# One block for both FFN stages of an encoder layer

## What was changed

`ffn_up` and `ffn_down` become one function, `ffn`, with one program block. Its tensors of the down stage are still laid over those of the up stage, and PSUM is declared as two quads of banks that both stages use. The first four chunks of P1 (`FIRST`) go through two early slots (`EARLY`) in the places of `raw`, `b_hi[:, 0]` and `b_lo[:, 0]`, with tokens and weights both in the slot; all later chunks go through the rings as before. The sample's chunks 0 to 3 load whole rows of `w_down`, since the first four left halves were not kept. In the first up step the products and the work on ScalarE and VectorE stand in another order. A tensor of 24 floats a partition is held at the far end of the on-chip memory, so that all tensors placed from that end start 96 bytes lower.

```diff
+    RAWS, RING, EARLY, FIRST = 4, 3, 2, 4
...
+        x_quad = b.ps("fd_xps", [P, 4, PW])
+        y_quad = b.ps("fd_yps", [P, 4, PW])
+        x_ps, y_ps, w_ps, v_ps = (x_quad[:, i] for i in range(4))
+        up, z_ps = y_quad[:, 0:3].rearrange("p a n -> p (a n)"), y_quad[:, 3]
+        early_hi, early_lo = (t[:, 0].rearrange("p k g n -> p (k g n)").rearrange("p (s n) -> p s n", s=EARLY)
+                              for t in (b_hi, b_lo))
+        early_raw = raw.rearrange("p k g n -> p (k g n)").rearrange("p (s j n) -> p s j n", s=EARLY, j=2)
...
             if name == "P1":
-                got.append((wd[:, k, 0:PW], w_down[k * P:(k + 1) * P, 0:PW]))
+                got.append((dst[:, 1] if n < FIRST else wd[:, k, 0:PW], w_down[k * P:(k + 1) * P, 0:PW]))
             if name == "S":
-                cols = slice(PW, D) if k < HF else slice(0, D)
+                cols = slice(PW if FIRST <= k < HF else 0, D)
...
         @block.sync
             def load(n):
-                if n >= RAWS:
+                if n < EARLY:
+                    sp.wait_ge(t_split, NF)
+                elif n < FIRST:
+                    sp.wait_ge(lo_done, n - EARLY + 1)
+                elif n >= FIRST + RAWS:
                     sp.wait_ge(lo_done, n - RAWS + 1)
...
-            for n in range(N):
+            load_up(1)
+            for i in range(NF - 1):
+                if i + 2 < NF:
+                    load_up(i + 2)
+                store_act(i)
+            for n in range(FIRST):
                 load(n)
-                if n == 3:
+            sp.wait_ge(product["P3"], NF)
+            for n in range(FIRST, N):
+                load(n)
+                if n == FIRST + 1:
+                    store_act(NF - 1)
+                if n == FIRST + RAWS:
+                    sp.wait_ge(stored, 16 * NF)
                     load_x1("P2")
                     load_x1("S")
...
         @block.scalar
             def high(n):
...
+                if n < EARLY:
+                    act.wait_ge(product["P3"], NF - 1)
+                    act.wait_ge(product["SU"], NF - 1)
+                elif n < FIRST or n >= FIRST + RING:
+                    act.wait_ge(*slot_freed(n))
+                else:
+                    act.wait_ge(product["P3"], NF)
...
             for g in range(2):
                 first_weights_high(g)
-            act.wait_ge(zeroed, 6)
+            token_sums_high("S3")
             copy_p1(0)
             weight_sums_high(0)
+            act.wait_ge(zeroed, 6)
             copy_sample_gate(0)
-            for name in ("S3", "S4"):
-                token_sums_high(name)
-            copy_sample_up(0)
+            token_sums_high("S4")
+            weights_high(1)
             copy_u2(0)
             copy_u3(0)
-            weights_high(1)
+            copy_sample_up(0)
             weight_sums_high(1)
...
                 if i + 1 < NF:
                     weights_high(i + 1)
+                else:
+                    for n in range(EARLY):
+                        high(n)
...
         @block.vector
             dve.wait_ge(const_loaded, 32)
-            gate_b(0)
-            up_b(0)
             weights_low(1)
             weight_sums(1)
+            gate_b(0)
+            up_b(0)
...
                     weight_sums(i + 1)
+                else:
+                    for n in range(EARLY):
+                        low(n)
...
-            finish(NF - 1)
+            up_a(NF - 1)
+            conv_up(NF - 1, 0)
+            conv_up(NF - 1, 1)
+            low(EARLY)
+            conv_up(NF - 1, 2)
+            low(EARLY + 1)
+            multiply(NF - 1)
...
         @block.tensor
             p1(0)
             p2(0)
             sample_gate(0)
             p4(0)
-            sample_up(0)
             p6(0)
-            p7(0)
             p5(0)
+            p7(0)
+            sample_up(0)
             p3(0)
...
                 for t in range(4):
+                    if n == 0:
+                        pe.wait_ge((copied["U3"], block_done["GA"], block_done["GB"], copied["SU"])[t], NF)
...
+    right_end.enter_context(nc.sbuf_tensor("right_end", [P, 24], FP32, side="right"))
```

More of the change, by code:

```diff
@@ L2212, in _, with ffn @@
             turn(NT - 1)
-def ffn_up(nc, hi, lo, turned, first_up, w_up, conv_w, conv_b, act_t):
+def ffn(nc, hi, lo, h_held, turned, first_up, w_up, conv_w, conv_b, act_t, w_down, x1_dram, out):
     GAP = SEQ + 1
@@ L2230, in ffn_up @@
     A_COLS, B_COLS, S_COLS = slice(1, 1 + PW), slice(1 + PW, 1 + 2 * PW), slice(GAP + 1, GAP + 1 + DEC)
+    HF = NF // 2
+    RAWS, RING, EARLY, FIRST = 4, 3, 2, 4
+    SAMPLE_COLS = slice(SEQ + 1, SEQ + 1 + DEC)
+    ORDER = (("P1", HF), ("S", NF), ("P5", HF), ("P6", HF), ("P2", HF), ("P7", HF), ("P3", HF), ("P4", HF))
     with ExitStack() as ctx:
         b = Bufs(nc, ctx)
-        s_lo = ctx.enter_context(nc.sbuf_tensor("ff_slo", [P, TP, KC, P], F32R, side="right"))
-        raw = b.sb("ff_raw", [P, KC, 2, P])
@@ L2235, in ffn_up @@
[L2235 to L2245, removed]
@@ L2246, in ffn_up, with sb @@
-        u2_sb = b.sb("ff_u2", [P, PW])
-        u3_sb = p1_sb
-        up = b.ps("ff_up", [P, 3 * PW])
-        x_ps, y_ps, w_ps, z_ps, v_ps = (b.ps(f"ff_{n}ps", [P, PW]) for n in "xywzv")
+        up_held = ExitStack()
+        def sb(name, shape, dt=FP32, side="left"):
+            tensor = up_held.enter_context(nc.sbuf_tensor(name, shape, dt, side=side))
+            return tensor[tuple(slice(None) for _ in shape)]
+        hi, lo = hi[:, :, :], lo[:, :, :]
+        s_lo = sb("ff_slo", [P, TP, KC, P], F32R, "right")
@@ new lines, in ffn @@
+        raw = sb("ff_raw", [P, KC, 2, P])
+        s_hi = sb("ff_shi", [P, 2, HALF, PW], F32R)
+        t_hi = sb("ff_thi", [P, KC, 2, P], F32R)
+        t_lo = sb("ff_tlo", [P, KC, 2, P], F32R)
+        b_hi = sb("ff_bhi", [P, 2, KC, 2, P], F32R)
+        b_lo = sb("ff_blo", [P, 2, KC, 2, P], F32R)
+        taps = sb("ff_taps", [P, 2 * NF, 3])
+        bias = sb("ff_bias", [P, 2 * NF])
+        pad_g = sb("ff_padg", [P, PAD])
+        pad_u = sb("ff_padu", [P, PAD])
+        gate = sb("ff_gate", [P, PAD])
@@ new lines, in ffn @@
+        p1_sb = sb("ff_p1", [P, PW])
+        u2_sb = sb("ff_u2", [P, PW])
+        u3_sb = p1_sb
+        up_held.close()
+        h_held.close()
+        wd = b.sb("fd_w", [P, NF, D])
+        c_lo = b.sb("fd_lo", [P, RING, 3 * PW], F32R)
+        sums = b.sb("fd_sums", [P, HF, PW])
+        p5 = b.sb("fd_p5", [P, 4, PW])
+        u2p5 = b.sb("fd_u2p5", [P, 4, PW])
+        p1x = b.sb("fd_p1x", [P, 4, PW])
+        x1b = b.sb("fd_x1", [P, 2, 4, PW])
+        c_hi, d_raw = (ctx.enter_context(nc.sbuf_tensor(n, shape, dt, side="right")) for n, shape, dt in (
+            ("fd_hi", [P, RING, 3 * PW], F32R), ("fd_raw", [P, RAWS, 2, PW], FP32)))
@@ L2258, in ffn_up @@
         gated, acted, stored = b.sem("ff_gated"), b.sem("ff_acted"), b.sem("ff_stored")
+        early_loaded, loaded = b.sems("fd_e", EARLY), b.sems("fd_l", RAWS)
+        x1_loaded = b.sems("fd_x1l", 2)
+        added, hi_done, lo_done, multiplied = b.sem("fd_add"), b.sem("fd_hid"), b.sem("fd_lod"), b.sem("fd_mm")
+        done = {n: b.sem(f"fd_{n}") for n, _ in ORDER}
+        taken = {n: b.sem(f"fd_t{n}") for n, _ in ORDER}
+        p5_x1, u2p5_x1 = b.sem("fd_p5x"), b.sem("fd_u2x")
+        out_stored = b.sem("fd_stored")
         block = b.block()
@@ L2299, in ffn_up, with raw_of, split_of @@
         TERMS = ((0, 0), (0, 1), (1, 0))
+        steps = [(name, k) for name, count in ORDER for k in range(count)]
+        last_step = {}
+        for n, (name, _) in enumerate(steps):
+            last_step[name] = n
+        N = len(steps)
+        def raw_of(n):
+            return early_raw[:, n % EARLY] if n < FIRST else d_raw[:, (n - FIRST) % RAWS]
+        def split_of(part, n):
+            if n < FIRST:
+                return (early_hi, early_lo)[part][:, n % EARLY]
+            return (c_hi, c_lo)[part][:, (n - FIRST) % RING]
@@ new lines, in loads @@
+        def loads(n):
+            name, k = steps[n]
+            a = act_t
+            dst = raw_of(n)
+            tokens = {"P1": [(k, TA)], "P2": [(HF + k, TA)], "P3": [(HF + k, TA)], "P4": [(HF + k, TB)],
+                      "P5": [(k, TB), (HF + k, TB)], "P6": [(k, TA)], "P7": [(k, TA), (k, TB)], "S": [(k, SAMPLE_COLS)]}[name]
+            got = [(dst[:, j, 0:cols.stop - cols.start], a[f][:, cols]) for j, (f, cols) in enumerate(tokens)]
+            if name == "P1":
+                got.append((dst[:, 1] if n < FIRST else wd[:, k, 0:PW], w_down[k * P:(k + 1) * P, 0:PW]))
+            if name == "S":
+                cols = slice(PW if FIRST <= k < HF else 0, D)
+                got.append((wd[:, k, cols], w_down[k * P:(k + 1) * P, cols]))
+            return got
@@ new lines, in loaded_after, with multiplied_after, slot_freed @@
+        def loaded_after(n):
+            if n < FIRST:
+                return early_loaded[n % EARLY], 32 * (n // EARLY + 1)
```

(239 more changed lines are left out.)

212 lines of the change are left out of this document (removed).

## The computation

```python
x = x + mix @ w_out
u = dwconv_centred(rms_norm(x, norm2_w) @ w_ffn_up, ffn_conv_w, ffn_conv_b)   # width-3 convolution along the tokens
gate, up = u[..., :D_FF], u[..., D_FF:]
return x + (jax.nn.silu(gate) * up) @ w_ffn_down
```

## The kernel as it stood

| | us |
|---|---|
| median of 3 runs (2077.67 to 2082.72) | 2078.49 |
| the profiled execution | 2083.04 |
| its span | 2080.9 |
| TensorE matmul busy | 1946.4 |
| VectorE busy | 1409.4 |
| ScalarE busy | 728.3 |

### Profiler output for the unedited kernel

How to read it: one execution, slowest core, us unless ns; L and a number is a source line. 1 busy time by engine, 2 the same in 40 slices (tenths; PEclk the granted TensorE clock), 3 DMA queues, 4 the chain that set the end, 5 groups by cost and what they waited for, 6 DMA issues and landing times. The chain is left out here.

```text
span 2080.9 us, 28237 instructions
## 1 busy us (share of the span) xinstructions
PE 1946.4 (94%) x10246; PEld 1664.3 (80%) x10246; DVE 1409.4 (68%) x1991; ACT 728.3 (35%) x1384; POOL 226.6 (11%) x248
## 2 busy tenths in 40 slices
PE   4999999999786999987999979999999999699998
PEld 3787888878686899976888867888888888588887
DVE  6664678555665788866232678778877777467976
ACT  5111122121575666743001343223332222244443
POOL 2000286430233010000000000000000000000000
PEclk7999999999767999988999989999999999899999
DMA  5423323223454111133521212222222221466463
GB/s 168 126 83 91 115 92 117 103 78 118 163 165 170 39 41 64 71 110 131 202 81 49 97 54 66 66 66 66 66 66 70 78 71 46 165 208 219 125 189 102
DMA packets 138537, 218.42 MB, mean 105 GB/s; under 512 B 11536, under 2 KB 73776, under 8 KB 137136
## 3 DMA queue, kind: packets, MB, share of 16 engines
q1 hardware_dynamic: 109168, 173.40, 26.2%
q10 hardware_dynamic: 29248, 43.41, 5.9%
HBM read 159.53 MB, written 57.24 MB: 104 GB/s over the span
## 5 line engine op out<-in xcount | busy, mean ns | idle before, releaser
L656 PE MATMUL pj_bank<-pj_whi,act_hi 128*128 128x512 f32 x400 | 159.6, 399 | 0.0
L656 PE MATMUL pj_bank<-pj_whi,act_lo 128*128 128x512 f32 x400 | 156.0, 390 | 0.0
L656 PE MATMUL pj_bank<-pj_wlo,act_hi 128*128 128x512 f32 x400 | 155.7, 389 | 0.0
L1090 ACT ACTIVATE at_pr<-at_sm,at_nm 128x385 f32<-128x385 f32 (+1 forms) x160 | 91.9, 574 | 71.6 <-DVE at_nm L1160 55.7
L1225 PEld LDWEIGHTS at_ops<-at_v,at_pt 128*128 128x128 f32 x832 | 112.2, 192 | 2.4 <-DVE at_pt L1143 2.0
L1225 PE MATMUL at_ops<-at_v,at_pt 128*128 128x64 f32 (+1 forms) x832 | 111.4, 266 | 1.0 <-DVE at_pt L1143 0.9
L1160 DVE CUSTOM_DVE_ANT_0 at_sm<-at_sps,at_mask,at_nsink 128x384 f32<-128x384 f32 (+1 forms) x160 | 90.0, 563 | 27.7 <-PE at_sps L1241 13.5
L2556 PE MATMUL ff_vps<-h_hi,ff_blo 128*128 128x256 f32 x352 | 99.4, 282 | 0.0
L2556 PE MATMUL ff_vps<-h_lo,ff_bhi 128*128 128x256 f32 x352 | 99.3, 282 | 0.0
L2556 PE MATMUL ff_vps<-h_hi,ff_bhi 128*128 128x256 f32 x352 | 99.3, 282 | 0.0
L2823 ACT ACTIVATE fd_hi<-fd_raw 128x512 fp32r<-128x512 f32 (+1 forms) x77 | 44.0, 571 | 129.4 <-PE fd_yps L2916 56.1
(11 more groups left out here) (356 smaller groups left out, 5560.8 us busy)
## 6 DMA issues: line engine op xcount, KB each, us to landing
fd_raw<-scratch_act SPq DMA_DIRECT2D x99, 256.0 KB, 2.8
ff_raw<-w_up SPq DMA_DIRECT2D x42, 512.0 KB, 4.7
pj_raw<-w_in SPq DMA_DIRECT2D x28, 512.0 KB, 3.6
scratch_act<-ff_gate SPq DMA_DIRECT2D x22, 640.5 KB, 3.2
sf_rows<-scratch_acs_rows SPq DMA_DIRECT2D x10, 1024.0 KB, 7.7
wo_raw<-w_out SPq DMA_DIRECT2D x16, 512.0 KB, 3.7
scratch_proj<-hd_pieces ACTq DMA_DIRECT2D x30, 256.0 KB, 2.1
n_x<-tokens SPq DMA_DIRECT2D x14, 512.0 KB, 4.2
```

The costliest lines, as they stand in the source:

```text
L656: m = nc.tensor.matmul(out, left(a, k), right(c, k), start=(k == 0 and i == 0), stop=(k == KC - 1 and i == 2))
L1090: nc.scalar.activation(pr[:, h % 4, 0:w], sm[:, h, 0:w], ACT.Exp, bias=nm[:, s, h:h + 1], scale=-1.0, accum_out=rowsum[:, s, h:h + 1]).the ...
```

## On the chip

Faster: a run takes 1.2% less time than it did.

The kernel takes 2055.89 us (median of 4 runs, 2052.67 to 2058.08) against 2079.31 us for the kernel before (2077.67 to 2082.72): a ratio of 0.9883, 95% interval 0.9862 to 0.9904, that is 23.4 us less. The span of the profiled execution fell from 2080.9 to 2050.9 us, TensorE's busy time from 1946.4 to 1931.3 us, and the mean granted clock rose from 0.957 to 0.964. The profiled pair lies 30.0 us apart, more than the medians: 6.5 us of that are there before the first up product, whose start varied from 1221.2 to 1227.7 us over the eight executions of this study (with and without the change).

What follows compares the result with a forecast made beforehand. TensorE was taken to bound the kernel from the second up step to the last down product, so only its idle stretches could be won: 16.4 + 2.6 + 3.4 - 1.5 = 20.9 us, from 2078.5 to 2057.5 us, range 2053 to 2065.

Steps and rivals of the forecast that it cites:

- TensorE's wait between the stages goes, 16.4 us: Between the FFN stages: early loading and splitting of four P1 chunks removes nearly all of TensorE's 16.4 us wait.
- The first down product no longer runs slowly after the pause, 2.6 us: First P1 product: its 132 matmuls took 32.48 us against 29.92 us later; without the pause the 2.6 us should go.
- a stall in the handover, 1.5 us: Handover to the down stage: splitting reused early slots and loads delayed by the last store cost 1.5 us in all.
- the splits of the reused slots: Handover: two ScalarE copies of 0.57 us and two VectorE subtractions of 0.80 us, 2.7 us against a 2.72 us step.
- the delayed loads: Handover: the last store also delays some loads; no size of its own, within the 1.5 us in all.
- The waits of the first up steps go, 3.4 us: First up steps: new order and earlier splits fill waits of 2.6 us (split weight sums) and 0.8 us (block sum).
- The shift of the far-end tensors: VectorE's far-end accesses twice as slow: x_prompt additions 19.5 us more, as many again elsewhere, about 2096 us; slower 0.03.

## Afterwards

### Why the prediction was right, and what it left out

The forecast was 2057.5 us, a gain of 21 us; measured were 2055.9 us and 23.4 us. **The main cause is the gap between the FFN stages: TensorE stood still for 16.4 us and now does not stand still at all.** Loaded after the last up product and split after VectorE's tail, the same first chunks made TensorE wait 8.5 us again, and the kernel took 2064.1 us. So this gain is half that the store and the load no longer stand in the path (one block), half that the splits go ahead of 7 us of VectorE work (the early slots). The boundary of the two blocks as such, from the landing of the last store to the first load behind it, was 0.4 us.

- *TensorE's wait between the stages goes, 16.4 us: right.* From the last up product to the first down matmul it was 16.6 us, and is 0.
- *The first down product no longer runs slowly after the pause, 2.6 us: right, but given back.* It no longer starts at the lower clock. In the kernel before that clock cost 2.1 of the 2.6 us: its first ten matmuls took 4.35 us, and ten take 2.27 us later.
- *Against it a stall in the handover, 1.5 us: right in kind, too small, and the wrong part was priced.* It is 2.4 us, so the first down product takes 32.43 us after the change as it took 32.48 us before. The estimate worked out the splits of the reused slots and named the delayed loads only beside them. Those loads are nearly all of it: chunks 6 and 9 stood in the one queue behind the wait for the last activation and behind 2 MB of x1, and with the store two chunks later and x1 four chunks later that product took 30.07 us. The splits fit: two copies in 1.15 us and two subtractions in 1.29 us, 2.4 us a chunk where the prediction had 2.7 us, since the mean of 0.80 us that it took for a subtraction also counts some of twice the size.
- *The waits of the first up steps go, 3.4 us: right in kind, too small.* A third wait of 0.7 us was left out, and each wait costs a restart besides. With the old order put back the three waits and their restarts cost 4.9 us (the kernel 2061.7 us); from the kernel before to the changed one the two steps became 5.0 us shorter, beside the 0.4 us that the shift of the far-end tensors gave them.
- *The shift of the far-end tensors: the wrong sign.* The prediction named it only as the strongest way to be slower, through VectorE: twice the 19.5 us of the additions into x_prompt. Those took 19.5 us again. It is TensorE that the shift helps: an up step takes 24.84 us in place of 25.04 us. Added alone to the kernel before, it made that kernel 0.4% faster (2073.7 against 2080.9 us), which its trace puts at 5.7 us; taken out of the changed kernel, it cost 10 us, since that kernel reads one operand of nearly every down matmul from the far end.
- *The end of the program: not seen.* The kernel clears a block's semaphores one by one on GpSimd, in the block that follows; those of the last block come after everything else. The clears in the kernel before beside the first down loads, its clears at the end, and those of the changed kernel at the end (count, ns, first and last start in us):

```profile
L87 POOLq EVENT_SEMAPHORE_RANGE_CLEAR  x33: 44/44/44, 1797.4 to 1799.7; - x33
...
L87 POOLq EVENT_SEMAPHORE_RANGE_CLEAR  x29: 44/44/44, 2078.6 to 2080.5; - x29
```

```profile
L87 POOLq EVENT_SEMAPHORE_RANGE_CLEAR  x64: 44/44/44, 2046.1 to 2050.6; - x64
```

  Before, the 33 of the up stage were cleared while the down stage ran; the merged block leaves 64 to the end. There 29 clears take 2.0 us and 64 take 4.5 us: 2.5 us lost, as much as the last stretch grew (38.0 against 35.5 us).

The measured terms fit the two profiles. From the first up product to the end it is 853.2 us before and 829.7 us after, 23.5 us less: 16.6 (gap) + 5.0 (first steps) + 4.4 (shift, in the up steps) + 0 (first down product: clock against stall) - 2.5 (clears). Ahead of it the shift gives 1.3 us in the input projection. That makes 24.8 us, against 23.4 us measured (interval 20.0 to 28.7). That the forecast came out so close is partly luck: two terms that it lacked, the shift's 5.7 us and the clears' -2.5 us, have opposite signs, and so have the 1.6 us that it missed in the first steps and the 1.1 us that it promised from the first down product.

### What to carry to other kernels

When two stages meet, read the gap between them as a chain (VectorE's tail, store, load, split) and ask which links one block removes and which only earlier work removes: here it was half and half. What fills the gap then moves the bound to the queue that feeds it, so put loads that the next steps need ahead of stores and loads that are needed later. A change of placement is a change of its own: time it alone, and look at each engine that reads the moved tensors, not only at the one you expect.

### What the runs showed of the hardware

Matmuls of 128x512 float32r with an operand at the far end start 227 to 230 ns apart with the pad and 230 to 234 ns without it; those with all operands at the near end, which start at multiples of 128 as well, mostly 226 to 228 ns either way. VectorE's time on the same tensors did not change (1221 ns). The Trainium skill, "SBUF — State Buffer", section "Operand start alignment", gives element size as the rule for a legal start and says of it "This is about legality, not speed". In these runs the start changed the speed. Only these two places were tried: both are multiples of 32, so a boundary of 32 bytes does not account for it, and which one does is open.
- Clearing one semaphore on GpSimd takes 0.07 us at the end of the program, where nothing hides it: 64 of them, 4.5 us.
- After an 8.5 us pause the granted clock in the stretch that follows was 0.50, the 1.2 GHz level, and the matmuls of 512 columns started some 427 ns apart instead of 227 ns; the first seven took 3.0 us, and seven take 1.6 us at 2.4 GHz. After the 16.4 us pause of the kernel before, the first ten took 4.35 us instead of 2.27 us. So these two pauses cost their length and 1.4 and 2.1 us more.
